# A decoder block on eight cores: group maxima, key tables, row buffers and the turned selection mask

### What is the reference?

```python
h = rms_norm(x, g_mix)
u_conv, q, k, v, qi, ki, wi, gc, ga = split(h @ w_in)     # 5192 columns
q, k, qi, ki = (apply_rope(t, cos, sin) for t in (q, k, qi, ki))
# conv branch: GLU, causal depthwise conv of 31 taps, layer norm, silu, projection
y_conv = conformer_conv(u_conv, ...)
# attention branch, for each block of 128 queries
scores = einsum('bqhs,bqh->bqs', relu(einsum('bqhd,bsd->bqhs', qi, ki)), wi)   # 8 heads of 64
_, idx = top_k(where(causal, scores, -inf), 256)          # the 256 best keys of each query
p = softmax(q . k[idx] * 64 ** -0.5)                       # 8 heads of 64
y_attn = (p . v[idx]) @ w_attn_out
x = x + (sigmoid(gc) * y_conv + sigmoid(ga) * y_attn) @ w_o
# experts: 4 groups, best group, then the best 2 of its 4 experts, 256 wide
x = x + hier_moe(rms_norm(x, g_ffn), ...)
return rms_norm(x, g_final)
```

### Which lines change?

The tables of the keys are computed in the conv stage, in two halves of 16 blocks, in small steps between VectorE's other work and with ScalarE's sine at the end of four of the 16 iterations. The weights of the key stage are requested in the conv stage, into the place of the conv's diagonal matrices, once the last conv has been read. `rope_tables_steps` is the old `rope_tables_dve` as a generator that yields after every one to three operations, and `rope_table_act` is one sine of the old `rope_tables_act`. The normalised values of the conv and its output gate (`nrm`, `sgc`) have one buffer instead of two. The memory fill of V writes the two columns of ones of each head alone.

```diff
@@ -258,13 +265,18 @@
             cosO = sb("cosO", [128, NS, 32], F32, s2)
             sinO = sb("sinO", [128, NS, 32], F32, s2)
             rt = rope_tables_alloc("o", NS, s2)
+            pif = sb("pif", [128, NB], I32, s2)
+
+            cosF = nc.alloc_sbuf_tensor_at("s_cosF", [128, NB, 32], F32, offset=TABLES)
+            sinF = nc.alloc_sbuf_tensor_at("s_sinF", [128, NB, 32], F32, offset=TABLES + 4096)
             wB = sb("wB", [128, 8, 4104], BF16, s2)
             wco = sb("wco", [128, 4, D], BF16, s2)
...
-            Dg = sb("Dg", [128, 124, 128], BF16, s2)
+            Dg = nc.alloc_sbuf_tensor_at("s_Dg", [128, 124, 128], BF16, offset=DIAG)
+            wA1 = nc.alloc_sbuf_tensor_at("s_wA1", [128, 8, 1088], BF16, offset=DIAG)
             ones = sb("ones", [128, 128], F32, s2)
             two = lambda name, shape, dt: [sb("%s%d" % (name, i), shape, dt, s2) for i in range(2)]
             xt2 = two("xtB", [128, D], F32)
...
                 for kc in range(4):
                     pool.dma_start(out=wco[:, kc, :], in_=wco_d[kc * 128:(kc + 1) * 128, :]).then_inc(sg("a2_ld_wg"), 16)
                 pool.memset(ones[:], 1.0).then_inc(sg("a2_ones"), 1)
+
+                qpool.wait_ge(sg("a2_pc"), NS)
+                for kc in range(8):
+                    pool.dma_start(out=wA1[:, kc, 0:1024], in_=w_in_v[:, kc, C_K:C_K + 1024]).then_inc(sg("a1_ld_w"), 16)
+                    pool.dma_start(out=wA1[:, kc, 1024:1088], in_=w_in_v[:, kc, C_KI:C_KI + 64]).then_inc(sg("a1_ld_w"), 16)
...
-                        tgt = (sgc2, sgas2)[g // 2][p]
+                        tgt = (sgc, sgas2[p])[g // 2]
                         act.activation(tgt[:, (g % 2) * 4:(g % 2) * 4 + 4, :], pgv, AF.Sigmoid).then_inc(sg("a2_gate"), 1)
+                    if j % 4 == 2:
+                        half, k = (j // 4) // 2, (j // 4) % 2
+                        rope_table_act(2 + j // 4, rt, (sinF, cosF)[k][:, NS * half:NS * (half + 1), :])
...
@@ -537,8 +561,18 @@
                         dve.tensor_tensor(gT2[p][:, c, :], puv[:, 0, :], sgl[c % 2][:], ALU.mult).then_inc(sg("a2_gT"), 1)
                     if j + 2 < NS:
                         recip(j + 2)
+
+                    if j in (0, 8):
+                        half = j // 8
+                        qdve.wait_ge(sg("a2_ldposf"), 16)
+                        qdve.wait_ge(sg("sincos"), 2 + 2 * half)
+                        dch.step(dve.tensor_copy(rt["pi"][:], pif[:, NS * half:NS * (half + 1)]))
+                        dch.settle()
+                        rope_full = rope_tables_steps("a2_", rt, NS, 2 + 2 * half)
+                    for _ in range(2):
+                        next(rope_full, None)
                     qdve.wait_ge(sg("a2_pc"), j + 1)
-                    csb, mean, msq, rstd, nrm = csb2[p], mean2[p], msq2[p], rstd2[p], nrm2[p]
+                    csb, mean, msq, rstd = csb2[p], mean2[p], msq2[p], rstd2[p]
...
@@ -601,10 +636,7 @@
             with ExitStack() as s1:
-                cosF = sb("cosF", [128, NB, 32], F32, s1)
-                sinF = sb("sinF", [128, NB, 32], F32, s1)
-                rtf = rope_tables_alloc("f", NB, s1)
-                wA = sb("wA1", [128, 8, 1088], BF16, s1)
...
@@ -617,16 +649,12 @@
                 B_TP, B_K, B_V, B_KI, B_TB = (0, 1), (2, 3), (4, 5), 6, 7
                 def a1_sp():
-                    rope_tables_sp("a1_", rtf, pos_full)
                     for ti in range(NB):
                         qsp.wait_ge(sg("a1_hb"), ti - 1)
                         sp.dma_start(out=xtA[ti % 2][:], in_=x_full[ti * 128:(ti + 1) * 128, :]).then_inc(sg("a1_x%d" % (ti % 2)), 16)
                 def a1_pool():
-                    for kc in range(8):
-                        pool.dma_start(out=wA[:, kc, 0:1024], in_=w_in_v[:, kc, C_K:C_K + 1024]).then_inc(sg("a1_ld_w"), 16)
-                        pool.dma_start(out=wA[:, kc, 1024:1088], in_=w_in_v[:, kc, C_KI:C_KI + 64]).then_inc(sg("a1_ld_w"), 16)
-                    pool.memset(V[:], 1.0).then_inc(sg("a1_V1"), 1)
+                    pool.memset(V[:].rearrange("p n (h d) -> p (n h) d", h=8)[:, :, 64:66], 1.0).then_inc(sg("a1_V1"), 1)
                 def a1_pe():
...
-                    rope_tables_act("a1_", rtf, cosF, sinF)
                     pre(0)
                     pre(1)
...
                     recip(0)
                     hT_of(0)
                     recip(1)
```

```diff
-                stages = [("idx", 0), ("msk", 0), ("idx", 1), ("idx", 2)]
+                stages = [("idx", 0), ("idx", 1), ("idx", 2)]
                 for i in range(NS):
                     if i + 3 < NS:
                         stages.append(("idx", i + 3))
                     stages.append(("att", i))
...
-                tiles_of = {"idx": lambda j: 4 * chunks[j], "att": lambda j: 2 * (j + 1), "msk": lambda j: groups[j]}
-                pairs_of = {"idx": (1, 2), "att": (0, 1, 2), "msk": (1, 2)}
+                tiles_of = {"idx": lambda j: 4 * chunks[j], "att": lambda j: 2 * (j + 1)}
...
+                blocks_to = [sum(2 * (i + 1) for i in range(j % 2, j + 1, 2)) for j in range(NS)]
...
                                          ).then_inc(sg("b_ldq%d" % (j % 2)), 16)
                     sp.dma_start(out=br[:], in_=br_d).then_inc(sg("b_ldbr"), 16)
+                    def transpose_mask(j):
+                        nkb = 2 * (j + 1)
+                        if j >= 1:
+                            qsp.wait_ge(sg("b_tile"), tile0["att", j - 1] + tiles_of["att"](j - 1))
+                        for g in range(groups[j]):
+                            qsp.wait_ge(sg("b_msk"), group0[j] + g + 1)
+                            for kb in range(8 * g, min(8 * g + 8, nkb)):
+                                sp.dma_start(out=Mb[:, kb, :], in_=msk[:, kb * 128:(kb + 1) * 128],
+                                             transpose=True).then_inc(sg("b_ldtr%d" % (j % 2)), 16)
+
                     loads_a(0)
                     loads_b(0)
                     loads_a(1)
                     loads_b(1)
                     loads_a(2)
-                    for i in range(NS - 2):
+                    transpose_mask(0)
+                    for i in range(NS):
                         if i + 3 < NS:
                             loads_a(i + 3)
-                        loads_b(i + 2)
+                        if i + 1 < NS:
+                            transpose_mask(i + 1)
+                        if i + 2 < NS:
+                            loads_b(i + 2)
                 def b_pool():
                     for kc in range(4):
...
                                                 start=(pr == 0 and h == 0), stop=(pr == 3 and h == 1))
                             ins.then_inc(sg("b_accmm"), 1)
-                    def mask(j):
-                        nkb = 2 * (j + 1)
-                        for g in range(groups[j]):
-                            u = tile0["msk", j] + g
-                            qpe.wait_ge(sg("b_evict"), before[u])
-                            qpe.wait_ge(sg("b_msk"), group0[j] + g + 1)
-                            tbv = bf(half(u, 0)[:])
-                            for k in range(min(8, nkb - 8 * g)):
...
+                            qpe.wait_ge(sg("b_ldtr%d" % (j % 2)), 16 * blocks_to[j])
                             for hg in range(2):
                                 pl = half(u, hg)
...
                             if t % 4 == 1 and cc >= 1:
                                 sums(cc - 1)
                         sums(chunks[j] - 1)
-
-                    def mask(j):
-                        nkb = 2 * (j + 1)
-                        for g in range(groups[j]):
-                            u = tile0["msk", j] + g
-                            gn = min(8, nkb - 8 * g)
...
-                        dch.step(dve.tensor_reduce(gmx[:, 0:256], sc[:, 0:L - 256].rearrange("p (m g) -> p g m", g=256), AX.X, ALU.max))
+                        dch.step(dve.tensor_reduce(gmx[:, 0:256], sc[:, 0:L - 256].rearrange("p (g m) -> p g m", g=256), AX.X, ALU.max))
                         dch.step(dve.tensor_reduce(gmx[:, 256:257], sc[:, L - 256:L], AX.X, ALU.max))
...
                         if j >= 1:
                             qdve.wait_ge(sg("b_thr"), update_no[j, NIT])
-                            qdve.wait_ge(sg("b_tile"), tile0["msk", j - 1] + groups[j - 1])
+                            qdve.wait_ge(sg("b_ldtr%d" % ((j - 1) % 2)), 16 * blocks_to[j - 1])
                         for g in range(groups[j]):
                             a, b = 1024 * g, min(1024 * g + 1024, nkb * 128)
-                            dve.tensor_scalar(msk[:, a:b], sc[:, a:b], st2[j % 2][:, 4:5], None, ALU.is_ge).then_inc(sg("b_msk"), 1)
+                            dve.tensor_scalar(msk[:, a:b], sc[:, a:b], st2[j % 2][:, 4:5], -MBIG, ALU.is_lt, ALU.mult).then_inc(sg("b_msk"), 1)
```

(92 more changed lines are left out.)

### Where does the old version spend its time?

One profiled execution on the slowest core, in us unless ns is written; L12 is line 12 of the kernel. 1 busy time (PEld: TensorE's weight loads), 2 busy tenths in 40 slices (PEclk: granted clock), 3 DMA queues, 4 the chain that ended last, 5 costly groups with the idle time before them and its releaser, 6 DMA issues.

```text
span 2064.0 us, 46111 instructions; the slowest of 8 cores (2051.1 to 2064.0 us)
## 1 busy us (share of the span) xinstructions
PE 1591.7 (77%) x16369; PEld 1027.4 (50%) x16369; DVE 1277.6 (62%) x2101; ACT 1126.8 (55%) x1714; POOL 425.9 (21%) x1065
## 2 busy tenths in 40 slices
PE   0788888888870998567888888898988686299984
PEld 0587878787860555113334334453666454154431
DVE  7434342424227898379899999999980464552244
ACT  1444444444331776557888888898877242123322
POOL 4000000000004000565544433322220010130033
PEclk9999999999995999678899999999998797599997
DMA  9411111111103332233443332225551888133244
GB/s 155 89 45 43 46 43 45 42 46 42 33 28 64 114 123 73 54 50 52 55 55 50 47 42 40 39 28 69 53 53 28 275 255 292 57 119 143 83 154 173
DMA packets 112236, 169.97 MB, mean 82 GB/s; under 512 B 22224, under 2 KB 73680, under 8 KB 111760
## 3 DMA queue, kind: packets, MB, share of 16 engines
q0 software_dynamic: 67840, 88.61, 23.0%
q1 hardware_dynamic: 44176, 78.41, 12.5%
HBM read 173.54 MB, written 62.39 MB: 114 GB/s over the span
## 4 chain that ended last, share of the span: by engine, by line
PE 33%; DVE 29%; issue 21%; DMA 7%; POOL 4%; ACT 4%; DVEq 1%; SPq 1%; another core or an unknown queue 0%; POOLq 0%; ACTq 0%
DVE s_junk L1085 10%; PE bank L1573 6%; PE bank L402 5%; PE bank L422 5%; PE bank L393 4%; PE bank L251 4%; DMA s_sgab<-sga_d 3%; DVE s_gmx L1070 3%; DMA s_xg<-x_d,s_tok_i 2%; ACT s_Eb L1042 1%; PE bank L431 1%; PE bank L242 1%; PE bank L390 1%; DVE s_Dg L514 1%; DVE s_msk L1096 1%
## 5 line engine op out<-in xcount | busy, mean ns | idle before, releaser
L1085 DVE TENSOR_SCALAR_CACHE_REDUCE s_junk<-s_sc,s_st 128x4096 uint8<-128x4096 f32 (+14 forms) x210 | 537.4, 2609 | 48.8 <-POOL s_st L885 39.2
L1022 ACT ACTIVATE s_hb<-bank 128x1024 bf16<-128x1024 f32 (+1 forms) x288 | 267.6, 1031 | 56.9 <-PE bank L925 56.0
L1042 ACT ACTIVATE s_Eb<-bank 128x1024 bf16<-128x1024 f32 x272 | 275.2, 1024 | 43.0 <-PE bank L980 21.5
L976 PE MATMUL bank<-s_Mb,s_ident 128*128 128x512 bf16 x544 | 208.5, 383 | 11.5 <-ACT s_sc L1013 9.9
L980 PE MATMUL bank<-s_qTb,s_KT 128*128 128x256 bf16 x1088 | 209.9, 275 | 0.0
L945 PE MATMUL bank<-s_hb,s_sgd 128*128 128x512 bf16 (+1 forms) x576 | 185.5, 409 | 13.9 <-ACT s_hb L1022 7.2
L925 PE MATMUL bank<-s_kiT,s_qiTb 64*128 64x512 bf16 (+1 forms) x576 | 121.5, 422 | 71.7 <-DMA s_qiTb<-qiT_d 34.7
L242 PE MATMUL bank<-s_ident,s_hb 128*128 128x128 bf16 (+1 forms) x792 | 60.4, 222 | 126.4 <-ACT s_hb L673 60.8
L1573 PE MATMUL bank<-s_wring,s_hTb 128*128 x608 | 143.2, 384 | 5.4 <-issue 4.3
L980 PEld LDWEIGHTS bank<-s_qTb,s_KT 128*128 128x128 bf16 x1088 | 106.7, 98 | 72.1 <-issue 5.0
L925 PEld LDWEIGHTS bank<-s_kiT,s_qiTb 64*128 64x128 bf16 x576 | 33.0, 95 | 208.0 <-issue 207.9
(11 more groups left out here) (278 smaller groups left out, 2900.7 us busy)
## 6 DMA issues: line engine op xcount, KB each, us to landing
s_wring<-wbf_d POOLq DMA_DIRECT2D x48, 512.0 KB, 11.2
s_xtA<-x_full SPq DMA_DIRECT2D x32, 512.0 KB, 3.8
s_xtB<-x_own SPq DMA_DIRECT2D x16, 512.0 KB, 4.7
wbf_d<-w_gate POOLq DMA_DIRECT2D x32, 256.0 KB, 4.3
wbf_d<-w_up POOLq DMA_DIRECT2D x32, 256.0 KB, 4.3
wbf_d<-w_down POOLq DMA_DIRECT2D x16, 512.0 KB, 8.3
s_xob<-x_own SPq DMA_DIRECT2D x16, 512.0 KB, 5.6
x_d<-s_x1r SPq DMA_DIRECT2D x16, 512.0 KB, 6.6
```

What stands on the lines that cost most here:

```text
L976: pe.matmul(pl[:, 0:512].rearrange("p (a b) -> p a b", a=4), ident[:], Mb[:, kb, :].unsqueeze(1).to_broadcast([128, 4, 128]), start=True, ...
L1022: act.activation(A4[t % 4][:, :, 0:W], pair_ap(u, W), AF.Relu).then_inc(sg("b_evict"), 1)
L1042: act.activation(E3[(block0[j] + kb) % 3][:].rearrange("p (a b) c -> p a (b c)", a=2), pair_ap(u, 512), AF.Exp, scale=ATT_SCALE).then_inc( ...
L1085: dve.tensor_scalar(junk2[n % 2][:, 0:L], sc3[j % 3][:, 0:L], st[:, 4:5], 0.0, ALU.is_ge, ALU.add, accum_out=st[:, 5:6]).then_inc(sg("b_pa ...
```

### How long did it take before?

| | |
|---|---|
| time, median of 3 | 2067.32 us (2065.16 to 2171.1) |
| profiled execution | 2065.62 us; slowest core's span 2064.0 us, granted clock 0.905 |
| busy over the span | PE 77%, DVE 62%, ACT 55%, POOL 21% |
| conv stage to key stage, 600 to 680 us | PE busy 17.6 us of 80 |
| attention stage, 1300 to 1520 us | PE 190.9, DVE 216.0, ACT 189.6 us busy of 220; clock 0.96 |
| last attention block | mask ready 1550.2, last matmul 1591.3 us |
| x load of the key stage, from issue to landing | 3.8 us (median), the first request at about 617.7 us |
| SP's issue of a plain load after the attention stage | 0.33 to 0.52 us |
| down projection, 1957.98 us to the end | 103 us for 19 blocks |

### What was expected?

Three stages each had their own limit: table building before the key stage, VectorE barely in attention, row gathers in the down projection. 2067 - 42 - 25 + 30 = 2030 us, range 1980 to 2140.

### Faster or slower?

Change in run time: +14.1%.

The changed kernel takes 2363.09 us in the median of 4 executions. The ratio to the kernel before is 1.1412, 95% interval 1.1292 to 1.1531. In some executions of any of these kernels the cores of a die run at a lower clock and the time is some per cent longer; the ratios and the times that are compared from here on leave those out, so the changed kernel counts as 2357.7 us. The profiled execution took 2368.45 us; its slowest core has a span of 2366.8 us at a granted clock of 0.846.

A forecast was written before the change was run, and what follows sets the result against it.

The forecast's parts named there:

- The sum over the steps: Attention stage: late-step pauses and the last block's wait, with the maxima's gain partly lost, add 30 us.
- the pause: Attention stage: TensorE and ScalarE stand still for 2(j+1) mask transposes queued on SP ahead of the next index queries.
- 7 us of slack a step: Attention stage: late steps pause 14 us, against which 7 us of slack was set.
- the last block's wait: End of the attention stage: the last block waits another 17 us alone for its mask transposes.
- The price of one transpose: SP's queue in the attention stage: 0.6 us estimated per transpose, a little above plain load issues of 0.33 to 0.52 us.
- The way to the slow side: Attention stage: about 1.2 us a transpose, over 120 us in late steps and tail, kernel near 2150; slower chance 0.30.
- The key stage's start: Conv to key stage: with tables ready and weights requested early, first key projection near 631 instead of 675.51, 42 us saved.
- The maxima: Attention stage, VectorE: contiguous groups instead of strided ones may save 20 us on the grouped maxima.
- The down projection: End of kernel: row gathers set the pace; eight buffers turn 103 us into about 78, 25 us saved.

### Why was the prediction wrong?

The kernel was forecast at 2030 us, a little faster, and measured 2363.09 us. The main cause is the turning of the selection mask by 272 DMA transposes that SP, the engine that requests the loads, issues ahead of the index queries that TensorE needs next. With the mask turned by TensorE again, SP's old order, and all else kept, the kernel takes 2013.4 us against 2357.7 us, so the transposes in that place cost 344 us.

- **The sum over the steps** was the step that failed most. The prediction named the pause rightly: TensorE and ScalarE stand still for the 2(j+1) transposes of a block, between the end of one attention block and the next index scores. But it charged only the late steps, less 7 us of slack a step for which it gave no row, and the last block's wait, and came to 30 us for the stage. The stage is 352 us longer (764.3 to 1116.3). In the trace the pause comes in every step: TensorE waits 14 times for index queries, 316.6 us in all, and 124.8 us for the masks of the last three blocks. No slack absorbed it: 272 times 1.23 us are 335 us of SP, and VectorE, the busiest engine of the stage before, came to idle 254.5 us because its scores are made behind the pause.
- **The price of one transpose** was mis-sized as well. It was put at 0.6 us, a little above SP's issues of plain loads (0.33 to 0.52 us); it is 1.23 us, twice that. The Trainium skill, "VectorE: DVE Perf Modes", section "The three transpose paths", puts a 128x128 bf16 transpose at 1309 ns by DMA and 390 ns by TensorE. The trace is near it on the DMA, with 1233 ns of SP for each; on TensorE, in the kernel that turns the mask there, the matmul of one block took 238 ns in the mean.
- **The price alone would not have saved the forecast.** With one transpose for up to eight blocks, 40 of them at 1.28 us, SP spends 51 us on them and the kernel takes 2060.3 us, 47 us above the one with TensorE's masks; with 272 it is 335 us of SP and 344 us of time. By these two pairs, as an estimate, 272 transposes at 0.6 us (163 us of SP) would give about 2175 us, above the range too. The way to the slow side that the prediction named, 1.2 us a transpose, has the same fault: it said that every step pauses 20 to 38 us, and counted a little over 120 us. Its own 2(j+1) at 1.2 us gives 5 to 38 us a step and 326 us in all. (The last block's 32 transposes are 19 us at 0.6 us, where it had 17.)
- **Order, not bandwidth.** With the same 272 transposes at the same 1.23 us, but the index queries requested ahead of them, the kernel takes 2080.1 us. So 278 of the 344 us come from where the transposes stand in SP's order. What is left lies at the end, where no index scores are left to run beside them: TensorE waits 140.2 us there for masks.
- **The clock is no cause of its own.** The mean granted clock of the attention stage falls from 0.90 to 0.77. In one of the pauses, from 1375 to 1411 us, where TensorE is busy for 8.5 of 36 us, it is 0.66; around the end of that pause, 1411 to 1426 us, it is 0.56, and over the 14 us after that 1.00. But the mean matmul hardly changes: 428 ns against 422 ns for the index scores, 388 against 383 ns for the mask's, together 6 us over all of them. The low mean lies where TensorE has little to do.
- **The key stage's start** was to come 42 us earlier (44 us by the figures given for it) and came 14.5 us earlier. The gap itself shrank about as forecast: from the end of the last conv to the first key projection it was 76 us and is 35 us. What was left out is the work moved into the conv stage, which became 27 us longer (last conv finished at 626.2 us, before at 599.6 us). VectorE did the steps of the key tables ahead of copying the conv's result out of PSUM, and TensorE's wait for that copy doubled from 15.1 to 30.5 us while the granted clock fell from 0.95 to 0.92. With the steps moved behind the normalised values, on top of TensorE's masks, the wait is 15.1 us, the clock 0.95, and the kernel takes 1990.5 us in place of 2013.4 us.
- **The maxima** were worth the forecast 20 us on VectorE: 54.4 to 34.3 us for 15 reductions. In the changed kernel nothing of it shows, as VectorE waits there; with TensorE's masks the stage is 9 us shorter than before.
- **The down projection** was forecast 25 us shorter, from 103 us; to the end of the span it was 106.0 us and is 74.6 us, 31.4 us shorter. TensorE waited 15.1 us for rows before and 0.4 us after, with its matmuls at 379 ns in place of 397 ns. The size was a little low, the mechanism right.

### What carries over to other kernels?

Before work goes to a DMA queue, count its instructions there and look at what is requested behind them: here 2 to 26 small requests ahead of the index queries stopped TensorE in every step, though the DMA engines were only 30% busy in that stage. Request the load first (278 us here), and ask for many blocks in one instruction (297 us here, without the other). Work that is moved under another stage has to be placed behind whatever that stage's limiting engine waits for; three to five small operations in front of it, in 12 of the 16 iterations, were worth 23 us here. A price that no row shows should be taken at both ends of its range and summed over every step, not over the ones that look tight.

### What did the runs show of the hardware?

- A DMA transpose of bf16 in SBUF keeps its issuing engine for 1.23 us for one 128x128 block and for 1.28 us for up to eight blocks in one instruction; the landing goes from 2.4 to 4.0 us. With 40 instructions for the same mask the kernel took 2060.3 us in place of 2357.7 us. The Trainium skill, "Advanced Engine Details and Errata", section "X-Bar Transpose (TRN2)", says that transpose DMAs on this chip are as fast as regular ones. In the trace the landing agrees, 2.4 us in the median against 3.1 us for the query loads of the same stage, but for a single block the issue does not: SP issues such a query load in 0.60 us (median of 32), less than half of 1.23 us.
- Single issues of a transpose took up to 4.64 us. Why is open.
- A maximum over contiguous runs costs VectorE 34.3 us where the same number of elements taken 1 KB apart cost 54.4 us.
